# The first two stages of an eight-core hybrid layer joined: tokens first, modulation by column blocks, two weight tiles at once

## What was changed

`start` and `project` become one stage, `front`, with one barrier. The order of the loads is: all tokens, the first weight tile, the first block of modulation weights, the second weight tile, the other seven blocks. A block of modulation weights holds the shift and the scale of 128 features (256 columns, 1 MB). Its eight k-tiles go to four groups of 32 output columns of the array, two to each, and a small matmul against `unit` adds the four groups and turns the row into columns. As each block is ready the tokens of these 128 features are modulated, split, and used at once by the first two tiles, which fill two halves of PSUM together. The rope keys are a tile of 32 features in plain f32, with the same column groups, and the swapped ones are made by the order of a later load. The gate row in `recurrence` uses column groups too. GpSimd makes the masks between its weight parts; VectorE takes all low parts of the tokens. The tiles come in another order, and `r` has four buffers in place of three.

```diff
-            for t in range(NT):
-                if t < KD:
-                    ...
-                    sp.dma_start(wm[:, t % RAWS, :], io["wm"][t * P:(t + 1) * P, 0:2 * D]).then_inc(wm_land[t % RAWS], 16)
-                tokens(t)
-            tokens(NT)
+            for t in range(NT):
+                sp.dma_start(src(t), io["x"][t * P:(t + 1) * P, :]).then_inc(x_land[t], 16)
+            sp.dma_start(src(NT), io["halo"]).then_inc(x_land[NT], 16)
+            weights(0)
+            modulation(0)
+            weights(1)
+            for k in range(1, KD):
+                modulation(k)
...
+            def modulation(k):                       # TensorE
+                pe.wait_ge(wm_land[k], 16)
+                if k:
+                    pe.wait_ge(rows_done, k)
+                w = slots[k % len(slots)]
+                for j in range(2):
+                    for g in range(4):
+                        i = 4 * j + g
+                        last = nc.tensor.matmul(mod_ps[g * HALF:(g + 1) * HALF, k % 2, :], cols_of(keep, "conds", 2 * i, HALF),
+                                                w[:, i * 2 * P:(i + 1) * 2 * P], start=j == 0, stop=j == 1)
+                last.then_inc(mod_mm, 1)
...
+            def rope_keys():
+                pe.wait_ge(w_kr_in, 16)
+                pe.wait_ge(drained, 1)
+                for half in range(2):
+                    for a, e in pieces_of(NTOK):
+                        for g in range(4):
+                            k = 4 * half + g
+                            last = nc.tensor.matmul(in_ps[0][g * HALF:(g + 1) * HALF, a:e], w_kr[:, k * HALF:(k + 1) * HALF],
+                                                    xt[:, k, a:e], start=half == 0, stop=half == 1)
+                last.then_inc(used, 1)
...
+            modulation(0)
+            columns(0)
+            modulation(1)
+            for k in range(KD - 1):
+                by_high(0, k)                        # w_hi x hi, w_lo x hi
+                if k == 0:
+                    columns(1)
+                elif k + 2 < KD:
+                    modulation(k + 2)
+                by_high(1, k)
+                if k == 0:
+                    modulation(2)
+                elif k + 2 < KD:
+                    columns(k + 2)
+                for n in range(2):
+                    by_low(n, k)                     # w_hi x lo
+                if k == 0:
+                    columns(2)
+            for n in range(2):
+                by_high(n, KD - 1)
+                by_low(n, KD - 1).then_inc(used, 1)
+            rope_keys()
+            for n in range(STORED, FULL):
+                full(n - 1)
...
+            columns(0)                               # VectorE
+            modulated(0)
+            weights_rest(1)
             for k in range(KD):
+                if k:
+                    columns(k)
+                    modulated(k)
+                rest(k)
...
             if kind == "gate":                       # TensorE in recurrence
-                for b in range(2):
-                    last = nc.tensor.matmul(gate_ps[b][0:2].rearrange("p c u t -> p (c u t)"), keep.silu[:, i, :],
-                                            w[:, b * 512:(b + 1) * 512], start=i == 0, stop=i == KD - 1)
+                out = gate_ps[i // 4][:].rearrange("p c u t -> p (c u t)")[:, i % 4 * P:(i % 4 + 1) * P]
+                for j in range(2):
+                    for g in range(4):
+                        k = 4 * j + g
+                        last = nc.tensor.matmul(out[quarter(g)], cols_of(keep, "conds", 2 * k, HALF), w[:, k * P:(k + 1) * P], start=j == 0, stop=j == 1)
```

More of the change, by code:

```diff
@@ new lines, with __init__, cut, spread @@
+HALF = 32
+LEVELS = range(5)
+CHUNK = 64
+GROUPS = 2 * PAIRS
+class Masks:
+    def __init__(self, nc, keep, work, link):
+        self.nc, self.keep, self.work, self.link = nc, keep, work, link
+    def cut(self, part, base, pattern, mult):
+        self.link(self.nc.gpsimd.affine_select(out=part, in_=part, compare_op=ALU.is_ge, fill=0.0, base=base,
+                                               pattern=pattern, channel_multiplier=mult))
+    def spread(self, dst, n):
+        for at in range(0, P, n):
+            rows = slice(at, at + n)
+            self.link(self.nc.gpsimd.tensor_copy(dst[rows], self.work[rows, None, rows].broadcast_to([n, GROUPS, n])))
+    def near(self):
+        keep, work, link = self.keep, self.work, self.link
+        link(self.nc.gpsimd.memset(work[:], 1.0))
+        self.cut(work[:], 0, [[1, P]], -1)
+        self.spread(keep.m_upto, CHUNK)
+        self.cut(work[:], -1, [[1, P]], -1)
+        for e, mask in enumerate(keep.m_near):
+            self.spread(mask, CHUNK)
+            top = slice(e * CHUNK, e * CHUNK + HALF)
+            link(self.nc.gpsimd.memset(mask[top, :, HALF:CHUNK], 0.0))
+    def level(self, j):
+        work, link, half = self.work, self.link, 1 << j
+        blocks = P // (2 * half)
+        link(self.nc.gpsimd.memset(work[:], 0.0))
+        part = work[:].rearrange("p (n two h) -> p n two h", two=2, h=half)[:, :, 0, :]
+        link(self.nc.gpsimd.memset(part, 1.0))
+        self.cut(part, -half, [[-2 * half, blocks], [0, half]], 1)
+        self.cut(part, 2 * half - 1, [[2 * half, blocks], [0, half]], -1)
+        self.spread(self.keep.m_level[j], CHUNK)
+    def pairs(self):
+        keep, work, link = self.keep, self.work, self.link
+        cut_pairs = work[:].rearrange("p (n two) -> p n two", two=2)
+        link(self.nc.gpsimd.memset(work[:], 1.0))
+        link(self.nc.gpsimd.memset(cut_pairs[:, :, 0], 0.0))
+        self.cut(cut_pairs[:, :, 1], 0, [[-2, P // 2]], 1)
+        self.cut(cut_pairs[:, :, 1], 0, [[2, P // 2]], -1)
+        self.spread(keep.m_level[0], HALF)
+        link(self.nc.gpsimd.memset(keep.left[:], 0.0))
+        for e in range(2):
+            link(self.nc.gpsimd.memset(keep.left[e * CHUNK:e * CHUNK + HALF, :], 1.0))
@@ L118, in start @@
     tiles = [*range(NT), NT]
     rows = lambda t: 2 if t == NT else P
-    src = lambda t: halo_in[:] if t == NT else x_in[:, t, :]
-    halves = lambda t, h: keep.xt[:, h * KD // 2:(h + 1) * KD // 2, t * P:(t + 1) * P]
+    src = lambda t: halo_in if t == NT else x_in[:, t, :]
+    halves = lambda t, h: xt[:, h * KD // 2:(h + 1) * KD // 2, t * P:(t + 1) * P]
+    end_of = lambda n: NTOK if n < FULL else OWN
+    PIECES = [(p, a, e) for p in range(PAIRS) for a, e in pieces_of(NTOK)]
+    PER = len(PIECES) // PAIRS
@@ L125, in _, with weights @@
         def _(sp):
+            def weights(j):
+                sp.dma_start(raw[:, j % RAWS, :], io["w_in"][WIDE[j]]).then_inc(landed[j % RAWS], 16)
+            def modulation(k):
+                if k >= len(slots):
+                    sp.wait_ge(mod_mm, k - len(slots) + 1)
+                sp.dma_start(slots[k % len(slots)], io["wm"][k]).then_inc(wm_land[k], 16)
             sp.dma_start(cols[:], io["cols"]).then_inc(cols_in, 16)
-            def tokens(t):
-                from_dram = io["halo"] if t == NT else io["x"][t * P:(t + 1) * P, :]
-                sp.dma_start(src(t), from_dram).then_inc(x_land[t], 16)
@@ L144, in _ @@
[L144 to L165, removed]
@@ new lines, in _ @@
+            sp.dma_start(src(NT), io["halo"]).then_inc(x_land[NT], 16)
[4 more added lines that the diff above has]
+                modulation(k)
+            sp.dma_start(w_kr, io["w_kr"]).then_inc(w_kr_in, 16)
+            for j in range(RAWS, WIDES):
+                sp.wait_ge(w_lo_done, j - RAWS + 1)
+                weights(j)
+            for m in range(PAIRS):
+                if m < 2:
+                    sp.wait_ge(w_lo_done, WIDES + m - RAWS + 1)
+                elif m == 2:
+                    sp.wait_ge(kk_mm, len(PIECES))
+                else:
+                    sp.wait_ge(lo_free, 1)
+                sp.dma_start(late[m], io["w_in"][T_R + m]).then_inc(late_landed[m], 16)
@@ new lines, in _, with modulation, columns, product @@
+            sp.wait_ge(kk_done, len(PIECES))
+            sp.dma_start(keep.up[:], io["up"]).then_inc(up_in, 16)
+            sp.wait_ge(up_in, 16)
+        @block.tensor
+        def _(pe):
+            def modulation(k):
+                pe.wait_ge(wm_land[k], 16)
[8 more added lines that the diff above has]
+                last.then_inc(mod_mm, 1)
+            def columns(k):
+                pe.wait_ge(rows_done, k + 1)
+                if k:
+                    pe.wait_ge(cols_read, k)
+                else:
+                    pe.wait_ge(halo_done, 1)
+                for half in range(2):
+                    last = nc.tensor.matmul(turn_ps[:, k, half, :], mod_rows[:, k % 2, half * P:(half + 1) * P], keep.unit[:, 0:2],
+                                            start=True, stop=True)
+                last.then_inc(turn_done, 1)
+            def product(j, k, w, h, start, stop):
+                for a, e in pieces_of(NTOK):
```

(207 more changed lines are left out.)

339 lines of the change are left out of this document (107 added, 232 removed).

## What the kernel has to compute

```python
def ada_mod(cvec, w_mod, b_mod):
    m = jax.nn.silu(cvec) @ w_mod + b_mod              # 1024 -> 3 * 1024
    shift, scale, gate = jnp.split(m, 3, axis=-1)

def project_in(h_res, mod, g_pre, w_in):
    shift, scale, _ = mod
    h = rms_norm(h_res, g_pre) * (1 + scale) + shift   # x and ctx have a shift and a scale each
    return jnp.split(h @ w_in, np.cumsum(IN_SIZES)[:-1].tolist(), axis=-1)

# out of h @ w_in, over all 1280 tokens: k, v (512 each), four low-rank inputs (64 each),
#   the key-value latent (256), the rope keys (32); over the own 128 tokens: r (512) and more
# k_rope = apply_rope(k_rope, cos, sin);  kk = k * k_k * rsqrt(sum over a head of (k * k_k)^2 + eps)
# out = h_res + ada_gate * rms_norm(merged @ w_out, g_post)
```

## The kernel as it stood

| | |
|---|---|
| median of three executions | 844.06 us (830.91 to 844.57) |
| the profiled execution | 831.07 us, span 829.3 us on core 6 (809.7 to 829.3 over the cores) |
| busy over the span | PE 92%, DVE 46%, ACT 34%, POOL 14% |
| 5 to 20 us | DMA share 0.97, 310 GB/s; granted clock 1.00 |
| 20 to 40 us | DMA share 1.00, 332 GB/s; granted clock 1.00 |
| 40 to 60 us | PE busy 12.3 of 20 us, DMA share 0.43; granted clock 0.86 |
| 60 to 80 us | PE 13.8, DVE 19.0, POOL 11.4 of 20 us; granted clock 0.88 |
| 80 to 90 us | PE 8.4 of 10 us; granted clock 0.66 |
| 100 to 250 us | PE 149.7 of 150 us; granted clock 1.00 |

### Profiler output for the unedited kernel

One profiled execution on the slowest core, in us unless ns is written; L12 is line 12 of the kernel. 1 busy time (PEld: TensorE's weight loads), 2 busy tenths in 40 slices (PEclk: granted clock), 3 DMA queues, 4 the chain that ended last, 5 costly groups with the idle time before them and its releaser, 6 DMA issues. The chain is left out here.

```text
span 829.3 us, 21318 instructions; the slowest of 8 cores (809.7 to 829.3 us)
## 1 busy us (share of the span) xinstructions
PE 764.7 (92%) x9352; PEld 594.4 (72%) x9352; DVE 385.3 (46%) x619; ACT 284.8 (34%) x603; POOL 118.8 (14%) x173
## 2 busy tenths in 40 slices
PE   5956999999999789999999999997989999979996
PEld 1334877778888448999999989987544367779842
DVE  1279337660101345688888777731290033332231
ACT  2454112210110134566666655432332144420101
POOL 8214221121110311011121111000304000000000
PEclk9989899999999997999999989975699999999999
DMA  8930110001030660000000030000569291019660
GB/s 259 331 126 26 51 51 26 26 26 51 26 106 35 180 181 3 3 4 5 3 5 4 4 130 3 4 4 2 165 224 284 110 308 48 1 41 293 226 228 25
DMA packets 16895, 75.22 MB, mean 91 GB/s; under 512 B 1826, under 2 KB 2082, under 8 KB 14500
## 3 DMA queue, kind: packets, MB, share of 16 engines
q1 hardware_dynamic: 16372, 71.90, 26.9%
q10 hardware_dynamic: 432, 1.97, 0.7%
HBM read 71.37 MB, written 2.49 MB: 89 GB/s over the span
## 5 line engine op out<-in xcount | busy, mean ns | idle before, releaser
L391 PE MATMUL in_ps<-h_hi,in_hi 128*128 128x512 f32 (+1 forms) x312 | 80.6, 367 | 9.1 <-ACT h_hi L515 9.1
L391 PE MATMUL in_ps<-h_lo,in_hi 128*128 128x512 f32 (+1 forms) x312 | 79.5, 363 | 3.1 <-POOL h_lo L474 2.8
L391 PE MATMUL in_ps<-h_hi,in_lo 128*128 128x512 f32 (+1 forms) x312 | 79.4, 364 | 0.0
L391 PEld LDWEIGHTS in_ps<-h_hi,in_hi 128*128 128x128 f32 x312 | 53.1, 192 | 19.4 <-ACT h_hi L515 10.2
L391 PEld LDWEIGHTS in_ps<-h_lo,in_hi 128*128 128x128 f32 x312 | 52.7, 191 | 14.4 <-POOL h_lo L474 3.7
L391 PEld LDWEIGHTS in_ps<-h_hi,in_lo 128*128 128x128 f32 x312 | 52.8, 192 | 9.9 <-POOL in_lo L468 0.5
L468 POOL TENSOR_TENSOR in_lo<-in_raw,in_hi 128x1024 fp32r<-128x1024 f32 x13 | 32.0, 2463 | 167.7 <-ACT in_hi L488 167.7
L435 DVE COPY rk<-in_ps 128x1280 f32<-128x1280 f32 x10 | 14.9, 1491 | 75.3 <-PE in_ps L391 75.3
L488 ACT ACTIVATE in_hi<-in_raw 128x1024 fp32r<-128x1024 f32 x13 | 13.7, 1058 | 99.8 <-PE in_ps L391 95.7
L1888 PE MATMUL gb_ps<-h_own,rk 128*128 128x128 f32 (+1 forms) x352 | 39.7, 275 | 1.1 <-PEq L2050 1.1
L1888 PEld LDWEIGHTS gb_ps<-h_own,rk 128*128 128x128 f32 x352 | 39.5, 191 | 1.4 <-issue 1.4
(11 more groups left out here) (296 smaller groups left out, 1500.9 us busy)
## 6 DMA issues: line engine op xcount, KB each, us to landing
rk<-w_in_dram SPq DMA_DIRECT2D x22, 512.0 KB, 5.8
wm<-wm_dram SPq DMA_DIRECT2D x8, 1024.0 KB, 19.8
in_raw<-w_in_dram SPq DMA_DIRECT2D x16, 512.0 KB, 3.8
rk<-w_merge_dram SPq DMA_DIRECT2D x3, 2048.0 KB, 9.3
gate_raw<-w_merge_dram SPq DMA_DIRECT2D x3, 2048.0 KB, 12.7
br_w<-w_merge_dram SPq DMA_DIRECT2D x6, 1024.0 KB, 16.3
x_in<-x_dram SPq DMA_DIRECT2D x10, 512.0 KB, 23.0
po_w<-w_out_dram SPq DMA_DIRECT2D x1, 4096.0 KB, 16.5
```

The source lines that it names most:

```text
L391: last = nc.tensor.matmul(out_ps[:, b, a:e], w[:, b, k * P:(k + 1) * P], h[:, k, a:e], start=k == 0 and w is w_hi and h is hi, stop=k == K ...
```

## On the chip

New time over old: 0.9711, so faster.

The changed kernel takes 805.31 us (median of four, 802.58 to 809.70); its ratio to the kernel before is 0.9711 (95% interval 0.9632 to 0.9790): 2.9% faster, 24 us of the 829 that this ratio gives for the kernel before. The profiled execution took 805.88 us, span 803.8 on core 0 (787.5 to 803.8).

The account below looks back on a forecast made before the run. TensorE bounds the projections from about 89 us on, before that loads, then modulation and split. Gains of 30, 9.5, 5 and at most 3 us make 47 off 831, or 784; a lower clock makes it 788, range 768 to 812.

Parts of the forecast that it names:

- the first two tiles: Projections: the first two weight tiles, accumulated while tokens are modulated, end near 73 us instead of near 103, 30 us earlier.
- The rope keys: Projections: four overlapping column groups take about 4.5 us in f32 where a tile took 14 us; 9.5 us gained with 1280 columns.
- The gate row: Recurrence: the gate row made in column groups gains 3 us at most, as its loads pace it.
- the `r` tiles and the barrier: End of the projections: the last `r` tile no longer waits 3.4 us for weights and a barrier goes; 5 us together.
- given back behind it: Allowance for a lower granted clock where TensorE works earlier and denser; it moves the forecast from 784 to 788 us.
- The step that failed: Start of the kernel: tokens land by about 20 us, are turned by about 27, and TensorE starts near 32.
- The length of the stretch: Projections: from TensorE's start near 32 us, eight k-steps of 4.8 us on VectorE's chain, both tiles done near 73.
- The strongest way to no gain: Modulation and rope keys: column groups run one after another, giving about 830 us; chance of within 2% 0.06.

## Afterwards

### Why the forecast was half right

The forecast was 788 us, 43 less than the 831 of the profiled execution; measured were 805 us and a gain of 24 to 26. The direction was right; the size was 1.7 times too large.

**The main cause of the gain** is that the stage in which tokens are loaded, modulated and projected ends 31.0 us earlier (248.3 in place of 279.3 us, mean of the cores). Two tiles of features are done 19.2 us earlier, the rope keys and the other full tiles add 8.8, the `r` tiles and the barrier 3.0. Three parts were taken back one by one. Loading five of the eight modulation blocks between the tokens again costs 12.5 us at the end of the full tiles, those of 128 features over all tokens (12.0 without a lower clock of two cores). Accumulating one tile instead of two during the modulation costs 7.6. The rope keys as a whole tile cost 11.1. That is 31.2 against the 28.0 gained there: each part is shown, but they do not simply add up.

**Where the missing 17 us lie**, forecast against measured, means of the cores: 30 against 19.2 for the first two tiles, 9.5 against 8.8 for the rope keys, 5 against 3.0 for the `r` tiles and the barrier, 3 against 2.3 in the recurrence, and 4 against 7.5 given back behind it. The first of these is the larger part.

**The step that failed** was that all tokens would be normalised and transposed ("turned") by about 27 us, close behind their loads, with the first product of the projections near 32 us. It came at 42.3. The loads were nearly as forecast: the last tile of tokens landed at 21.9 us on the slowest core. But the last turn ended at 35.8, 8.8 us late, and the tail from there to the first product was 6.4 us where I had 5. The turning is a ring: ScalarE squares two tiles of 128 tokens, VectorE scales them, TensorE turns them, and ScalarE waits to copy before it squares the next. Two tiles took 4.1 us, and 5.0 once the granted clock had fallen. With ScalarE's copy moved behind one more square they took 3.3 us, the last turn ended at 30.6 us and the first product came at 36.9. That is 5.4 of the 10 us missing; part of it may be the clock, as the time at the low level up to the first product fell from 15.5 to 7.5 us as well. The other 5 are 3.6 in the turning, which even so does not keep up with loads that end at 21.9 us, and 1.3 in the tail.

**The length of the stretch** from the first product to the end of the two tiles came out right, but not for the reason given: 41 us forecast, 41.7 measured on core 0 (42.8 to 84.5) and 40.9 as the mean. I had bound it by VectorE at 4.8 us for each block of 128 features; it was TensorE at 5.14, busy all of 60 to 80 us. The chain of VectorE and ScalarE takes 4.53, measured with only one tile beside it. That the two bounds lie so close was luck. The second tile so pays for part of itself.

**The rope keys** as four column groups of 32 features in place of a whole tile: 9.5 us forecast, 8.8 gained between the two kernels. The array does overlap four column groups: 48 instructions took 4.50 us. One after another they would take about 17, an estimate from the 0.43 us from one matmul of 512 columns in plain f32 to the next in the modulation of the kernel before. The Trainium skill's page "TensorEngine Tiling (Array Packing)" gives four-fold column tiling under "When to Use Tiling" for 32 columns on the weights' side; the trace agrees, with 3.8-fold. Put back as a whole tile the keys cost 11.1 us: they also fill a wait of 1.9 us for GpSimd's low part of the third weight tile.

**The `r` tiles and the barrier**: 5 us forecast from the last `r` tile's wait for its weights and one barrier fewer, 3.0 measured as the mean of the cores (12.5 us from the full tiles' end to the recurrence before, 9.5 now). The wait of 3.4 us had stood on the slowest core; four of the eight had none.

**The gate row** of the modulation, made in column groups too: up to 3 us forecast, none kept. It gains 1.1 to 1.2 us before the first scores of the recurrence, and turning it with weights of 128 rows costs 1.5 later. With the old gate row put back the ratio was 0.9689 against 0.9711, within the intervals. The rest of the 2.3 us gained in the recurrence is within what two executions of the kernel before differ by there, 3.2 us.

**What was given back later**: 4 us allowed for a lower clock where TensorE works earlier and denser. In the projections this did not come: from the first product to the full tiles' end the low level took 5.0 us, against 8.0 before. Instead 7.0 us were lost between the recurrence's last scores and the first gates of the stage behind it, where the forecast had nothing. Over 56 cores in seven profiles (the kernel before twice, the changed one, and four variants of it) this stretch takes 48.5 us plus 0.33 for each microsecond at the low level, and 1.5 more with the new turn of the gate row, within 0.6 us on any core. So 1.5 us are the turn, and 16.4 more microseconds at the low level make 5.4. The slowest core of each kernel shows it in the windows around that stretch, before and then changed:
```profile
530.00:590.00 60.00, 52.38 (x1154) 46.97 (x1146) 18.66 (x39) 18.89 (x51) 2.02 (x4) 0.69 0.07 19
```
```profile
502.00:566.00 64.00, 56.39 (x1160) 51.28 (x1154) 18.69 (x39) 21.10 (x52) 3.72 (x5) 0.65 0.12 43
```
At a higher clock, core 1 of the kernel before went through the same work in 53 us at 0.88:
```profile
521.00:574.00 53.00, 45.34 (x1177) 40.28 (x1175) 19.56 (x41) 19.16 (x52) 2.16 (x4) 0.88 0.11 40
```
Whether the change causes all of it stays open. The kernel before had 22.2 and 27.1 us at the low level there in two profiles, the changed kernel and its variants with the new gate row 28.6 to 38.6 in four, the variant with the old gate row 31.5. The means of the first two groups differ by 10.3 us (24.7 against 35.0), which is 3.4 us of time, but the nearest two profiles differ by 1.5. What makes the clock fall there was not tried. The Trainium skill's page "TensorE: Matmul & The Clock Gate" tells, under "What's actually happening", of a gate that goes by how busy TensorE has been recently and that does not start anew with the kernel. That cores with the same instructions come out at 12.5 and at 44.0 us in one execution of the kernel before agrees with it.

**The strongest way to no gain**, column groups that run one after another, did not come true (4.50 us for the rope keys, not 17).

### What to carry to other kernels

Before forecasting that a stage follows its loads, write down for each engine in turn what it waits for in program order; an engine that serves both ends of a pipeline closes it into a ring, and moving its late duty one item back can open it (here the first product came 5.4 us earlier by moving one line). A load phase and a loop that works on what lands do not simply hide in each other: here items that landed slowly held the loop up, and the loop's own pace then ran on for the rest. Making TensorE's work shorter where it waits for others anyway can buy nothing, and here the clock was lower with it: price it by the stage's end, not by the matmuls. A piece of work may also cover a wait of another engine, which comes to light only when it is taken out.

### What the hardware showed that I had not expected

- The clock fell with less work for TensorE, not more: the gate row in column groups left it 12.7 us busy of 20, and the granted clock there was 0.57 in place of 1.00.
- In the stretch behind the last scores a microsecond at half clock costs 0.33 us of time, on all 56 cores of seven profiles within 0.6 us.
- Between cores that run the same instructions the time at the low level in that stretch went from 7.7 to 44.0 us in one execution of the kernel before. That is 12 us of span (the stretch took 51.1 and 63.0), and the slowest core sets the time.
- The 128-row weight load of a turn that yields two columns took 334 ns at half clock, 16 times; the form with two rows took 214 ns, 8 times.
